# Conditioning sums of a two-layer decoder: column blocks on TensorE, chunks on VectorE beside the projections, rows through DRAM

### Which function is being tuned?

```python
cond = silu(c)                                   # (1, 1024)
for layer in range(2):
    ada = cond @ ada_w[layer] + ada_b[layer]     # ada_w (2, 1024, 6144) f32
    sh_a, sc_a, g_a, sh_f, sc_f, g_f = split(ada, 6)
    h = x * (1 + sc_a) + sh_a                    # x (512, 1024)
    mix = nsa_mixer(h, ...) if layer == 0 else swa_sink_mixer(h, ...)
    x = layer_norm(ALPHA * x + (1 + g_a) * mix)
    h = x * (1 + sc_f) + sh_f
    x = layer_norm(ALPHA * x + (1 + g_f) * grouped_moe(h))
```

### What does the change do?

The first 2048 columns are summed by TensorE alone: `cond` sits as the first of 32 columns (`cond32`, the rest zero), and each of 8 rows of blocks is multiplied in four products of 512 columns that go to four column blocks of the array (output partitions 0, 32, 64, 96 of one bank), accumulated over the three loads. x is loaded ahead of the weights, and three of its four row tiles are transposed for three blocks before the sums end. The bias is added and four small products turn the row into columns. The other 10,240 columns are five chunks of 2048 in 16 pieces each: three chunks (48 pieces) are added by VectorE during the projections, the last two (32 pieces) in the first 56 of 64 units of attention. Each chunk is reduced by four products with a one-hot column (`reduce_rows`), gets its bias, and goes to DRAM as rows; columns and broadcast gate rows are read back by DMA. The evacuations of kcvc, ksvs, kwvw and cmp all move to ScalarE. The output weights of layer 0 are loaded during attention.

```diff
-        acc = XT[:, PART:2 * PART]
-        acc_rest = ring[:, 2, PART:SLOT]
-        acc_next = ring[:, 0, :]
...
+        cond32 = WORK[:, 1024:1024 + KD * 32].rearrange("p (k m) -> p k m", k=KD)
+        BB = WORK[:, 1536:3072].rearrange("p (c n) -> p c n", c=3)
...
+        ada_rows = nc.dram_tensor("ada_rows", [5, PART], F32, kind="Internal").ap()
...
+        plan("row", "D", [7])
+        plan("ada0", "D")
+        plan("hT0", "ADA", [4, 5, 6])
+        plan("hT0b", "DADAD")
+        plan("kcvc", "AAAA")
+        plan("ksvs", "AAAAAA")
+        plan("row0", "D", [4])
+        plan("kwvw", "AAAAAA")
+        plan("gl", "A")
+        plan("hid", "AAAA")
+        plan("row1", "D", [5])
+        plan("glT", "A")
+        plan("cmp", "AA")
+        plan("row2", "D", [6])
         for layer in range(2):
-            if layer == 0:
-                plan("ada0", "D")
-                plan("hT0", "ADADADAD")
-                plan("kcvc", "ADAD")
-                plan("ksvs", "ADADAD")
-                plan("kwvw", "ADADAD")
-                plan("gl", "A")
-                plan("hid", "AAAA")
-                plan("glT", "A")
-                plan("cmp", "DD")
-                plan("rest", "DAAAA")
-            else:
+            if layer == 1:
                 for i in range(NT):
                     plan(f"xT1.{i}", "AD")
                 plan("kv", "ADADAD")
             for i in range(NT):
                 plan(f"wo{layer}.{i}", "DD")
-                if i == NT - 1 and layer == 0:
-                    plan("next", "DAAAA")
+                if layer == 0 and i == NT - 1:
+                    plan("row3", "D", [5])
+                    plan("row4", "D", [6])
...
+        CHUNKS = [(0, PART), (0, 2 * PART), (1, 0), (1, PART), (1, 2 * PART)]
+        PER = KD * PART // PIECE
+        EARLY, N_LATE = 3 * PER, 5 * PER
+        LATE_UNITS = 56
...
         def late_buffer(j):
-            return ring[:, 1, (j % DEEP) * PIECE:(j % DEEP + 1) * PIECE]
+            if j < EARLY:
+                b = j % DEEP
+                return ring[:, (2, 0, 1)[b // 2], 2 * PART + b % 2 * PIECE:2 * PART + (b % 2 + 1) * PIECE]
+            b = (j - EARLY) % DEEP_LATER
+            return ring[:, 1, PART + b * PIECE:PART + (b + 1) * PIECE]
...
+        def acc_of(c):
+            return [O[:, 0:2, :].rearrange("p a n -> p (a n)"), G[:, 0, :, :].rearrange("p s n -> p (s n)"),
+                    O[:, 0:2, :].rearrange("p a n -> p (a n)"), ring[:, 1, 0:PART], ring[:, 2, PART:2 * PART]][c]
+        def rows_of(c):
+            if c == 2:
+                return O[:, 3, 256:768]
+            return BB[:, (1, 2, None, 1, 2)[c], :]
         def late_until(t):
-            return min(sum(N_LATE), max(0, (sum(N_LATE) * t + PAIRS * U[0] - 1) // (PAIRS * U[0])))
+            return EARLY + min(N_LATE - EARLY, max(0, ((N_LATE - EARLY) * t + LATE_UNITS - 1) // LATE_UNITS))
...
-            release = {f"ada{q}": [(ada_sum, q + 1)] for q in range(3)}
-            release |= {"kcvc": used(["kcvc"]), "ksvs": used(["ksvs"]), "kwvw": used(["kwvw"])}
-            for n, name in enumerate(first_items):
-                freed = release[first_items[n - RING]] if n >= RING else None
-                if name.startswith("ada"):
-                    ada_item(int(name[3]), freed)
-                elif name in ("kcvc", "ksvs", "kwvw"):
-                    b = {"kcvc": 0, "ksvs": 1, "kwvw": 2}[name]
-                    matrix(name, win[:, c0 + 2 * b * KVW:c0 + 2 * (b + 1) * KVW], freed)
-                else:
-                    matrix(name, t["cmp_k_w1" if name == "w1k" else "cmp_v_w1"][0], freed)
-                if name == "ada0":
-                    sp.wait_ge(acc_zero, 1)
-                    sp.dma_start(acc[0:1, :], t["ada_b"][0:1, 0:PART]).then_inc(acc_bias, 16)
-                if name == "ada2":
-                    sp.dma_start(X[:, :, :], t["x"].rearrange("o (i p) n -> p (o i) n", p=P)).then_inc(x_in, 16)
+            def projection(name, freed):
+                b = {"kcvc": 0, "ksvs": 1, "kwvw": 2}[name]
+                matrix(name, win[:, c0 + 2 * b * KVW:c0 + 2 * (b + 1) * KVW], freed)
+            def bias_rows(c, dst):
+                layer, first = c
+                sp.dma_start(dst[0:P:32, :], t["ada_b"][layer, first:first + PART].rearrange("(j n) -> j n", j=4)).then_inc(bias_in, 16)
+            def pieces(first, last):
+                for j in range(first, last):
+                    if j >= EARLY + DEEP_LATER:
+                        sp.wait_ge(late_done, j - DEEP_LATER + 1)
+                    elif j >= EARLY:
+                        sp.wait_ge(product, stage["hid"][1] + 1)
+                        sp.wait_ge(late_done, EARLY)
+                    elif j >= DEEP:
+                        sp.wait_ge(late_done, j - DEEP + 1)
+                    of, k, o = late(j)
+                    done, _ = late_arrival(j)
+                    sp.dma_start(late_buffer(j), t["ada_w"][of, k * P:(k + 1) * P, o:o + PIECE]).then_inc(done, 16)
+            sp.wait_ge(pool_step, 1)
+            sp.dma_start(relb[0:BUCKETS, :], t["rel_bias"]).then_inc(rel_ready, 16)
+            sp.dma_start(OH, t["buckets"]).then_inc(oh_in, 16)
+            sp.dma_start(X[:, :, :], t["x"].rearrange("o (i p) n -> p (o i) n", p=P)).then_inc(x_in, 16)
+            ada_item(0, None)
+            sp.wait_ge(prep, 1)
+            bias_rows((0, 0), BB[:, 0, :])
+            bias_rows(CHUNKS[0], rows_of(0))
+            bias_rows(CHUNKS[1], rows_of(1))
+            ada_item(1, None)
+            ada_item(2, None)
+            projection("kcvc", None)
+            pieces(0, 2)
+            projection("ksvs", [(ada_used, 1)])
+            pieces(2, 4)
+            sp.wait_ge(ada_used, 2)
+            pieces(4, 6)
+            projection("kwvw", used(["row"]))
+            pieces(6, 12)
+            matrix("w1k", t["cmp_k_w1"][0], None)
+            pieces(12, 24)
+            sp.wait_ge(product, stage["ada0"][-1] + 1)
+            bias_rows(CHUNKS[2], rows_of(2))
+            matrix("w1v", t["cmp_v_w1"][0], used(["ksvs"]))
+            pieces(24, 42)
...
                 queries(0)
                 if layer == 0:
+                    pieces(42, EARLY)
                     sp.wait_ge(product, stage["cmp"][-1] + 1)
+                    sp.wait_ge(toeplitz, 16)
                 else:
                     queries(1)
+                    sp.wait_ge(toeplitz_near, 16)
                 biases(0)
                 biases(1)
                 if layer == 0:
-                    sp.wait_ge(acc_zero, 3)
-                    sp.dma_start(acc_next[0:1, :], t["ada_b"][1:2, :]).then_inc(next_bias, 16)
-                    pieces(0, late_until(4))
+                    pieces(EARLY, late_until(4))
                 for u in range(PAIRS * U[layer]):
                     pair, n = divmod(u, U[layer])
                     if n == 0:
@@ -522,18 +581,27 @@
                             biases(pair + 1)
                     if layer == 0:
                         pieces(late_until(u + 4), late_until(u + 5))
+                        if u == 24:
+                            matrix("wo0.0", t["nsa_w_out"][0][:, 0:512], used(["hid"]) + [(late_done, EARLY)])
+                            load("wo0.1a", ring[:, 0, 4096:6144].rearrange("p (k n) -> p k n", k=4),
+                                 t["nsa_w_out"][0][0:512, 512:1024].rearrange("(k p) n -> p k n", p=P))
+                            load("wo0.1b", ring[:, 2, 4096:6144].rearrange("p (k n) -> p k n", k=4),
+                                 t["nsa_w_out"][0][512:1024, 512:1024].rearrange("(k p) n -> p k n", p=P))
             sp.wait_ge(product, stage["kwvw"][-1] + 1)
-            sp.wait_ge(acc_zero, 2)
-            sp.dma_start(acc_rest[0:1, :], t["ada_b"][0:1, PART:]).then_inc(acc_bias, 16)
-            sp.wait_ge(toeplitz, 32)
             attention_loads(0)
-            sp.wait_ge(late_done, sum(N_LATE))
-            matrix("wo0.1", t["nsa_w_out"][0][:, 512:1024], None)
             sp.wait_ge(A[0]["heads"], PAIRS)
-            matrix("wo0.0", t["nsa_w_out"][0][:, 0:512], None)
+            def gate_rows(layer):
+                c = 3 * layer
+                for sub, (c, o) in enumerate(((c, 0), (c + 1, D))):
+                    sp.dma_start(G[:, layer, sub, :], ada_rows[c:c + 1, o:o + D].to_broadcast([P, D])).then_inc(gates_in, 16)
+            gate_rows(0)
+            bias_rows(CHUNKS[3], rows_of(3))
+            bias_rows(CHUNKS[4], rows_of(4))
...
             norm_params(0)
-            sp.wait_ge(product, stage["rest"][-1] + 1)
             first_expert(0, 0)
-            sp.wait_ge(product, stage["next"][-1] + 1)
-            first_expert(0, 1)
-            for n in (2, 3):
-                first_expert(0, n)
             for i in range(NT):
                 sp.wait_ge(ln_done, 0 * NT + i + 1)
                 sp.dma_start(tokens[0][i * P:(i + 1) * P, :], X[:, i, :]).then_inc(tokens_out[0], 16)
+            sp.wait_ge(product, stage["row3"][-1] + 1)
```

(218 more changed lines are left out.)

162 lines of the change are left out of this document (72 added, 90 removed).

### Where does the old version spend its time?

The page is one execution under the profiler, slowest core; times in us unless marked ns, Lnnn a source line. Parts: engine busy times, 40 slices in busy tenths (PEclk is TensorE's granted clock), DMA queues, the critical chain, the costliest instruction groups (busy, mean ns, idle before and its releaser), DMA issues.

```text
span 1212.9 us, 16235 instructions
## 1 busy us (share of the span) xinstructions
PE 1001.0 (83%) x6265; PEld 528.7 (44%) x6265; DVE 542.0 (45%) x1325; ACT 269.3 (22%) x764; POOL 284.6 (23%) x303
## 2 busy tenths in 40 slices
PE   4799997989897889992999981799999954999940
PEld 3646663555554464481333321454554442333310
DVE  4311203787878942527132326404453555222227
ACT  1111002444444520020121210114451011121200
POOL 4000111352535730101112113005461111112113
PEclk9999998989898979975999995799999966999975
DMA  8942106565665643037599938001046071899832
GB/s 327 388 143 70 36 3 241 158 224 191 220 194 179 223 158 121 0 150 289 215 358 400 411 115 301 1 32 56 18 157 243 0 312 49 312 386 410 339 122 119
DMA packets 66279, 232.63 MB, mean 192 GB/s; under 512 B 7082, under 2 KB 21506, under 8 KB 52850
## 3 DMA queue, kind: packets, MB, share of 16 engines
q1 hardware_dynamic: 57270, 207.69, 46.6%
q0 software_dynamic: 8928, 23.84, 5.3%
HBM read 220.95 MB, written 25.23 MB: 203 GB/s over the span
## 4 chain that ended last, share of the span: by engine, by line
PE 75%; DVE 12%; issue 5%; DMA 3%; POOL 3%; ACT 2%; SPq 0%; DVEq 0%; POOLq 0%; ACTq 0%
PE ps L791 67%; PE ps L949 4%; PE ps L1074 2%; DVE ring L1529 2%; DVE WORK L1566 2%; DVE O L1716 1%; DMA HT<-answers 1%; DMA ring<-in_ada_w 1%; POOL mv L714 1%; DVE XT L1434 1%; PE ps L1016 1%; ACT WORK L1315 1%; PE ps L1110 1%; DVE stats L1806 1%; DMA answers<-WORK,slot_rows 1%
## 5 line engine op out<-in xcount | busy, mean ns | idle before, releaser
L791 PE MATMUL ps<-ring,HT 128*32 128x512 f32 (+1 forms) x1856 | 288.0, 584 | 7.4 <-ACT HT L1356 4.7
L791 PE MATMUL ps<-HT,ring 128*128 128x512 f32 x384 | 180.2, 611 | 9.5 <-ACT G L1303 5.3
L701 POOL TENSOR_SCALAR WORK<-WORK,small,GT 128x128 f32<-128x128 f32 (+3 forms) x128 | 116.2, 917 | 157.3 <-DVE small L1574 156.9
L791 PEld LDWEIGHTS ps<-ring,HT 128*32 128x32 f32 (+1 forms) x1856 | 93.1, 116 | 137.3 <-issue 130.2
L1315 ACT ACTIVATE WORK<-WORK,mins 128x128 f32<-128x128 f32 (+5 forms) x192 | 101.2, 528 | 159.0 <-DVE mins L1566 159.0
L791 PEld LDWEIGHTS ps<-HT,ring 128*128 128x128 f32 x384 | 69.2, 191 | 95.3 <-issue 92.9
L1529 DVE SCALAR_TENSOR_TENSOR ring<-ring,cond 128x1024 f32<-128x1024 f32 x80 | 105.9, 1339 | 0.0
L949 PE MATMUL ps<-ident,WORK 128*128 128x128 f32 x432 | 69.9, 292 | 32.3 <-ACT G L1327 29.1
L791 PE MATMUL ps<-KTV,HT 128*32 128x512 f32 x576 | 87.6, 606 | 1.9 <-ACT HT L1356 1.9
L949 PEld LDWEIGHTS ps<-ident,WORK 128*128 128x128 f32 x432 | 52.8, 149 | 80.2 <-issue 60.0
L791 PE MATMUL ps<-ring,O 128*128 128x512 f32 x192 | 83.7, 593 | 0.7 <-ACT O L1338 0.7
(11 more groups left out here) (213 smaller groups left out, 1128.3 us busy)
## 6 DMA issues: line engine op xcount, KB each, us to landing
ring<-in_ada_w SPq DMA_DIRECT2D x80, 512.0 KB, 4.2
ring<-in_moe_w_gate SPq DMA_DIRECT2D x24, 1024.0 KB, 8.7
ring<-in_moe_w_up SPq DMA_DIRECT2D x24, 1024.0 KB, 11.3
ring<-in_moe_w_down SPq DMA_DIRECT2D x24, 1024.0 KB, 9.5
KTV<-in_moe_w_gate SPq DMA_DIRECT2D x8, 1024.0 KB, 11.0
KTV<-in_moe_w_up SPq DMA_DIRECT2D x8, 1024.0 KB, 13.6
KTV<-in_moe_w_down SPq DMA_DIRECT2D x8, 1024.0 KB, 11.8
ring<-in_ada_w SPq DMA_DIRECT2D x2, 3072.0 KB, 12.8
```

The costliest lines, as they stand in the source:

```text
L701: ins = nc.gpsimd.tensor_scalar(p, p, inverse[:, u % 4, a:a + 1], GT[:, i, g:g + 1], ALU.mult, ALU.mult)
L791: return nc.tensor.matmul(out, lhsT, rhs, start=start, stop=stop)
```

### How fast was the old version?

| | us |
|---|---|
| median of 3 runs | 1212.88 (1212.68 to 1215.54) |
| profiled execution, its own time | 1214.63 |
| its span in the profile | 1212.9 |
| TensorE busy | 1001.0 (83%) |
| VectorE busy | 542.0 (45%) |
| ScalarE, GpSimd busy | 269.3, 284.6 |
| chain that ended last | TensorE 75%, VectorE 12%, issue 5%, DMA 3%, GpSimd 3% |

### What was expected?

It took one chain ahead of the projections, VectorE's sums in attention and TensorE's sums after it as the bounds: 10.5 - 3.7 + 22 + 14 + 13.5 = 56, plus some 3 us for clock, gives 1154 us; range 1136 to 1174.

### Did it help?

New time over old: 0.9639, so faster.

The changed kernel takes 1169.13 us (median of 4 runs, 1166.75 to 1170.24), the kernel before 1212.78 us beside it: ratio 0.9639, 95% interval 0.9614 to 0.9663. It is faster by 43.7 us, inside the range, and 15 us short of the forecast.

The account below looks back on a forecast made before the run.

Parts of the forecast that it names:

- Attention, forecast 22 us: First attention: with 32 sums left of 80 VectorE gives back 64 us, 22 us of it on the path, part clock.
- The output stage, forecast 14 + 13.5 + 3: After first attention: "rest" sums gone 14 us, "next" less two reductions 13.5 us, better clock some 3 us.
- The two removals: Output stage: "rest" sums after attention gone, 14 us; "next" sums (16 us) replaced by two reductions (2.5 us), 13.5 saved.
- The 3 us for a better clock in the projection: Output stage: some 3 us saved by a better TensorE clock, added to the sum of 56.
- The start of the projections, forecast 10.5 us sooner: Ahead of the projections: x and weights queued early, projections start near 41 us instead of 52, 10.5 us sooner.
- the last weights at 31 us: Start of the kernel: about 10 MB at 410 GB/s after some 5 us, last conditioning weights landing near 31 us.
- 2.5 us of products behind them: Start: conditioning products in four column blocks, priced at the experts' 0.155 us each, leave 2.5 us behind the last landing.
- 7.5 us from there to the projections: Start: bias, 16 columns and last transposes after the conditioning products, before projections start near 41 us.
- The projections, forecast 3.7 us for three reductions: Projections: 126 us of TensorE have room for 48 sums on VectorE; three reductions there cost 3.7 us.
- the way I named for a slower kernel: Projections: 24 MB of pieces sharing DMA starve them by 60 us or more, 1220 us; slower given 0.02.

### Why was the prediction right in its direction and too large by a third?

- **The main cause of the 43.7 us.** Two stages gave them. The output stage after the first attention is 24.6 us shorter (129.2 to 104.7), because TensorE no longer reduces conditioning sums one column at a time: 13.9 us of such work after attention is gone, and 16.2 us in the output projection became 1.92. With only the one-column products of the kernel before merged into one product for each of the two places (most of the sums left out), the loads and all other code as before, the kernel was 12.3 us faster (1201.32 us). The first attention is 23.3 us shorter, for the greater part because VectorE has 32 sums of 1.3 us between its softmax steps there instead of 80. With 48 operations of that form and size put back into the changed kernel, and no load changed, attention took 14.8 us more and the kernel 13 to 14 us more (1183.54 us); the other 8.6 us of the stage have no run that shows their cause.

- **Attention, forecast 22 us, measured 23.3.** The size holds, and 14.8 us of it are shown to be VectorE's sums by the run with the operations put back. What the remaining 8.6 us are is open: those operations were 0.09 us shorter each than the sums of before, 24 MB less come by DMA, and the loads have another order. From the other side the effect was smaller: with 48 of the 80 sums of the kernel before thinned to 16 columns, all loads kept, attention was only 9.4 us shorter. TensorE's wait of 4.05 us in three units had stayed (in the first of them a full pair of sums stands beside the preparation of the next group); that is 4.4 us of the 13.9 missing, and the other 9.5 are not explained. With 8.6 of the 23.3 us not traced to the sums, that the forecast of 22 came this near may be partly luck. The sums also go with slower scalings on GpSimd: its 128 scalings of the softmax take 917 ns on average before, 670 with the change, 926 with the operations put back and 657 with the sums thinned. The Trainium skill, "GPSIMD Engine Reference", section 1, Specifications, states that GpSimd shares its interfaces to the on-chip memory with VectorE and contends with VectorE instructions that have two inputs there; these four means agree. But this isn't what the stage gained by: with GpSimd busy 82.9 us (sums thinned) and 118.2 us (operations put back) attention took about the same, 255.2 and 256.1 us. TensorE's granted clock over the stage went from 0.90 to 0.95 of full speed, while it was idle for 37 us before and 23 after; how much of the gain is clock was not measured apart.

- **The output stage, forecast 14 + 13.5 + 3, measured 24.6.** The two removals were right: 13.9 and 14.3. The 3 us for a better clock in the projection did not come: its four tiles took 56.7 us before and 56.9 after, at a granted clock of 1.00 both times. The low clock of this stage had been in the removed sums themselves (0.65 after attention, 0.69 in the output projection), so it went with them. And the second of the two groups of sums had stood in front of the last tiles' normalization; without it TensorE waits 2.0 us for VectorE's modulated tile where it hadn't waited, and 2.7 us in all are lost up to the last router product, another 0.7 up to the experts.

- **The start of the projections, forecast 10.5 us sooner, measured 0.1: this step failed.** The forecast was the last weights at 31 us, 2.5 us of products behind them, and 7.5 us from there to the projections. The products ended at 44.3 us instead of 33.5. I had priced them by the experts' mean and as if nothing else stood in TensorE's order. It waits 5.76 us for the first weights, runs the matmuls that follow at 1.06 us each instead of 0.60, and has three bias tables (7.7 us) between them; from 22.86 to 44.3 us it is never idle. With the tables moved ahead, into its waiting time, the 64 conditioning matmuls took 8.47 us instead of 13.8, projections started at 42.73 us, 9.2 sooner, and the kernel took 1163.89 us. With only a filler of TensorE work in the wait, the first 24 matmuls took 2.78 us instead of 5.34 and projections started at 45.90, 6.1 sooner. These two runs show the cause: TensorE's order, and its lower clock in this stretch; the filler, which changes the clock and not the order, gave 6.1 of the 9.2 us. (The 32 one-column products that the prediction counts at the start of the kernel before are 16; each stands in the trace as two matmuls.)

- **The clock.** Matmuls of 1.06 us behind the wait of 5.76 us match the row in which the granted clock is 0.51 (1.2 GHz, the lower level), those of 0.60 a row of 1.00 (2.4 GHz). In the first group the record still says 1.00 while each matmul takes 1.06 us. The Trainium skill, "TensorE: Matmul & The Clock Gate", Part 1, What's actually happening, states that the clock is gated to half when the engine has been idle; in the first group the run with the filler agrees. In that run's second group the clock was low (0.69) with no wait ahead of it, behind two bias tables. The Trainium skill, "TensorE: Matmul & The Clock Gate", Part 1, Seeing it yourself, has a caveat that the clock events of a trace have been observed to be unreliable; the row of 1.00 beside 1.06 us agrees with it, and I go by the duration. The kernel before may hide the same thing: from 38 to 52 us its record is 1.00, and its 32 transposes of x take 421 ns each (median), where the run with the tables moved ahead has 273.

- **The landing.** This part of the same step was off too: the last conditioning weights were expected near 31 us and landed near 35.6. With all later loads held back they still had landed only by 35.3 us, and the first of them were used at 22.9. Held so, some 11 MB had moved by 33.5 us, x and the three weight loads being 10 of them; DMA then fell idle, and the wait for the landing ended at 35.3. Holding the later loads brought nothing in total (1170.37 us). In the changed kernel TensorE came to the last weights only at 41.2 us, so this landing cost nothing there. With the tables moved ahead it is close behind the limit: the start of 42.73 us came near the forecast of 41 because the bias, columns and last transposes took 4.6 us at the higher clock instead of the 7.5 forecast, not because the landing was right.

- **The projections, forecast 3.7 us for three reductions, measured 1.8 for the whole stage.** Four column blocks at full clock take 1.06 us for all four products of a reduction. The 48 sums beside the projections starved nothing: the way I named for a slower kernel (24 MB of pieces delaying the projections by 60 us) did not occur.

- **The sum.** Forecast 10.5 - 3.7 + 22 + 14 + 13.5 + 3 = 59; measured in the profiled spans 0.1 - 1.8 + 23.3 + 24.6 - 0.6 behind it, 45.5 before rounding. Ten of the missing 14 us are the start.

### What carries over to other kernels?

When a reduction moves to TensorE, walk TensorE's whole order between the first landing and the consumer, and price its products at the lower clock if it has just waited; independent small work belongs in that wait, ahead of the products, not between them. Work of VectorE beside attention costs by where it stands, not only by its sum: 48 operations put back cost 14.8 us, and 48 thinned in other places gave 9.4. That another engine runs slower beside it is no cost until the stage is seen to wait for that engine. Products of one column are dear: 16 and 32 of them, merged, gave 12 us of a kernel of 1213.

### What did the runs show of the hardware that was not expected?

- 24 matmuls of 512 columns in four column blocks took 5.34 us behind a wait of 5.76 us and 2.78 us behind 7.5 us of filler. The record of the granted clock showed 1.00 in both.
- The same 24 took 4.52 us behind two bias tables (192 small bf16 matmuls, 5.04 us) with no wait ahead of them, at a granted clock of 0.69.
- GpSimd's scalings ran 917, 670 and 926 ns on average with 80, 32 and 32 + 48 two-input operations of 1024 columns on VectorE beside them, and 657 ns with 32 of 1024 and 48 of 16 columns.
